# Four modulation rows of layer 1 computed as scaled-weight sums on VectorE

## The edit

Rows 2 to 5 of layer 1 are taken off PE's 32-column product. For each, DVE multiplies every 128 x 512 block of the weight (the contraction on partitions) by its partition's conditioning value and adds it into one of two 128 x 512 accumulators: 16 instructions a row, 64 in all. They are placed after DVE's work on items 6 to 15 in the numbers of `SUM_STEPS`. PE then sums the accumulators over partitions with a weight or a moving operand of ones: rows 3 to 5 become columns in `sum_columns`, after item 27; row 2, whose accumulator starts from the bias, is spread over all partitions in `sum_rows`, where the gate product stood. The slot plan sorts free slots by when they come free, and the slots of these units are freed by DVE's progress.

```diff
+    where_second = stream.index(("lora",))
+    def order(at):
+        u = stream[held[at]]
+        if u in early:
+            return 0, early.index(u)
+        if u in LATER:
+            return 2, LATER.index(u)
+        return 1, held[at]
     for n, u in enumerate(stream):
         expert = u[0] in ("gu", "down")
+        if n > where_second and (not expert or WORK_SLOT not in free):
+            free.sort(key=order)
...
+LATER = [("mod", 1, 1, 0), ("mod", 1, 1, 1), ("oin", "ckv"), ("oin", "ql"), ("mod", 1, 2, 0), ("mod", 1, 2, 1), ("oin", "qd"),
+         ("mod", 1, 3, 0), ("mod", 1, 3, 1), ("oin", "kd"), ("mod", 1, 4, 0), ("mod", 1, 4, 1), ("mod", 1, 5, 0), ("oin", "vd"), ("mod", 1, 5, 1),
+         ("lora",), ("wout", 1, 0), ("wout", 1, 1)]
...
-        MOD_ITEM = 16
-        MOD_BANK = (6, 6, 6, 6, 6, 6, 7, 6, 6, 6, 7, 7)
+        MOD_BANK = (6, 6, 6, 6, 6, 6, 7, 6)
...
+        SUMMED = [(1, 2), (1, 3), (1, 4), (1, 5)]
+        SUMS = [[MR[:, h, :] for h in (0, 1)], [B[:, 2048 + 512 * h:2560 + 512 * h] for h in (0, 1)],
+                [B[:, 3072 + 512 * h:3584 + 512 * h] for h in (0, 1)], [GB[:, 0, 512 * h:512 * h + 512] for h in (0, 1)]]
+        SUM_STEPS = {6: 4, 7: 4, 8: 8, 9: 5, 10: 5, 11: 10, 12: 5, 13: 8, 14: 8, 15: 7}
...
+            if u[0] == "mod" and u[1:3] in SUMMED:
+                return "sum_done", 4 * TAPS + 2 * KC * SUMMED.index(u[1:3]) + KC * (u[3] + 1)
...
-                if i == MOD_ITEM:
-                    mod_multiply(8)
-                elif i == MOD_ITEM + 4:
-                    mod_turn(8)
-                elif i == len(ITEMS):
-                    mod_multiply(9)
+                if i == len(ITEMS):
+                    sum_columns()
...
-                if i == 2:
-                    mod_turn(9)
-                if 8 <= i < 16:
-                    mod_in_attention(i - 8)
...
-                    gates("a1", 1, 2, (1,), (0, 1))
-                elif i == n_units + 1:
-                    mod_turn(10)
-        def attention_scalar(act, mod_copy, gate_rows):
+                    sum_rows()
...
+            def sum_columns():
+                pe.wait_ge(sem("mod_cols"), 8)
+                for j in (1, 2, 3):
+                    pe.wait_ge(sem("sum_done"), 4 * TAPS + 2 * KC * (j + 1))
+                    for k in range(KC):
+                        mm = pe.matmul(bank[7][:, 16 * j + 2 * k:16 * j + 2 * k + 2], SUMS[j][k // 4][:, P * (k % 4):P * (k % 4) + P],
+                                       C("ones").to_broadcast([P, 2]), start=True, stop=True)
+                mm.then_inc(sem("mod_turned"), 1)
+            def sum_rows():
+                pe.wait_ge(sem("sum_done"), 4 * TAPS + 2 * KC)
+                for h in range(2):
+                    pe.matmul(bank[h][:, :], C("ones").to_broadcast([P, P]), SUMS[0][h], start=True, stop=True).then_inc(sem("gate_mms"), 1)
...
-            pe.wait_ge(sem("mod_cols"), 12)
+            pe.wait_ge(sem("mod_cols"), 9)
...
+            def mod_sum(n):
+                j, k, h = n // (2 * KC), n // 2 % KC, n % 2
+                unit = where[("mod",) + SUMMED[j] + (k // 4,)]
+                if n == 0:
+                    dve.wait_ge(sem("brow_in"), 80)
+                if n % KC == 0:
+                    loaded(dve, unit)
+                if n >= 2:
+                    dve.wait_ge(sem("sum_done"), 4 * TAPS + n - 1)
+                w, c, acc = columns(unit, 1024 * (k % 4) + 512 * h, 512), cs[:, k, 1:2], SUMS[j][h]
+                if k == 0 and j:
+                    ins = ts(acc, w, c, None, ALU.mult)
+                else:
+                    ins = dve.scalar_tensor_tensor(out=acc, in0=w, scalar=c, in1=acc, op0=ALU.mult, op1=ALU.add)
+                ins.then_inc(sem("sum_done"), 1)
+            waiting, summed = None, 0
             for i, (kind, t, p) in enumerate(ITEMS):
-                if kind == "vd":
-                    continue
-                sums(i)
-                if waiting is not None:
-                    rows_of(waiting)
-                    waiting = None
-                if kind in ("kd", "qd"):
-                    rows_of(i)
-                else:
-                    waiting = i
+                if kind != "vd":
+                    sums(i)
+                    if waiting is not None:
+                        rows_of(waiting)
+                        waiting = None
+                    if kind in ("kd", "qd"):
+                        rows_of(i)
+                    else:
+                        waiting = i
+                for _ in range(SUM_STEPS.get(i, 0)):
+                    mod_sum(summed)
+                    summed += 1
...
-            mod_columns(8)
+            sum_columns()
...
+            def sum_columns():
+                r = R_MODB + 48 + 8 * 3
+                dve.wait_ge(sem("mod_turned"), 9)
+                tt(mods[:, 1, 3:6, :, :].rearrange("p v k s -> p (v k) s"), bank[7][:, 16:64].rearrange("p (k s) -> p k s", s=2),
+                   par[:, r:r + 24].unsqueeze(2).to_broadcast([P, 24, 2]), ALU.add).then_inc(sem("mod_cols"), 1)
...
+            pool.wait_ge(sem("mod_turned"), 8)
+            link(pool.memset(MR[:, :, :], 0.0))
+            pool.dma_start(MR[0:1, :, :].rearrange("p a d -> p (a d)"), a["mod_b"][1:2, 2 * D:3 * D]).then_inc(sem("brow_in"), 16)
```

More of the change, by code:

```diff
@@ L453, in generator_kernel, with project_pe @@
         BLOCKS = {"kd": 4, "qd": 4, "ckv": 1, "ql": 2, "qm": 3, "kvm": 3}
-        def project_pe(pe, loaded, mod_multiply, mod_turn):
+        def project_pe(pe, loaded, sum_columns):
             def source(i):
@@ L509, in project_pe, with attention_pe @@
                     source(i)
-                if i == MOD_ITEM:
-                    mod_multiply(8)
-                elif i == MOD_ITEM + 4:
-                    mod_turn(8)
-                elif i == len(ITEMS):
-                    mod_multiply(9)
+                if i == len(ITEMS):
+                    sum_columns()
                 if i >= 2:
                     turn(i - 2)
-        def attention_pe(pe, mod_turn, mod_in_attention, gates):
+        def attention_pe(pe, sum_rows):
             pe.wait_ge(sem("cols"), count(99, NORMED))
@@ L567, in turn_o @@
                     pe.wait_ge(sem("o_cols"), i)
-                else:
-                    pe.wait_ge(sem("mod_rows"), 10)
                 pe.transpose(bank[6][:, 0:P], OR[i % 2], ident).then_inc(sem("o_turned"), 1)
@@ L587, in attention_pe, with attention_scalar @@
                     pe.wait_ge(sem("exp_done"), n_units - 1)
-                    gates("a1", 1, 2, (1,), (0, 1))
-                elif i == n_units + 1:
-                    mod_turn(10)
-        def attention_scalar(act, mod_copy, gate_rows):
+                    sum_rows()
+        def attention_scalar(act, gate_rows):
             def cols(i):
@@ L619, in attention_scalar @@
             for i, (kind, t, p) in enumerate(ITEMS):
-                if i == MOD_ITEM + 1:
-                    mod_copy(8)
                 if i == 2:
@@ L646, in attention_scalar @@
                 cols(len(ITEMS) - i)
-            mod_copy(9)
             n_units = len(UNITS)
@@ L681, in attention_scalar @@
                     o_squares(i - 2)
-                if i == 12:
-                    mod_copy(10)
                 if i < n_units:
@@ L689, in attention_scalar @@
                     turned_probs(i - 1)
-                if i == n_units:
-                    mod_copy(11)
-                elif i == n_units + 1:
+                if i == n_units + 1:
                     gate_rows("a1", (1,), (0, 1))
@@ L1030, in mod_part @@
                 return mm
[L1032 to L1042, removed]
             def mod_turn(i):
-                pe.wait_ge(sem("mod_rows"), 12 if i >= 10 else i + 1)
+                pe.wait_ge(sem("mod_rows"), i + 1)
                 if i:
@@ L1197, in route @@
                 pe.wait_ge(sem("first_hot"), L + 1)
-                pe.wait_ge(sem("mod_cols"), (7, 12)[L])
+                pe.wait_ge(sem("mod_cols"), (7, 9)[L])
                 w = ST * c
@@ L1451, in _ @@
                 pe.wait_ge(sem(f"ht_{i}"), ht_before("a1", i) + 8)
-            project_pe(pe, loaded, mod_multiply, mod_turn)
-            attention_pe(pe, mod_turn, mod_in_attention, gates)
-            mod_turn(11)
+            project_pe(pe, loaded, sum_columns)
+            attention_pe(pe, sum_rows)
             pe.wait_ge(sem("o_cols"), len(UNITS))
             project_out(1, lambda k, j: oT[:, k, j * P:(j + 1) * P], (2, 3))
-            pe.wait_ge(sem("mod_cols"), 12)
+            pe.wait_ge(sem("mod_cols"), 9)
             turn_raw(1, 0)
@@ L1671, in _ @@
             hcols("a1", 1)
-            attention_scalar(act, mod_copy, gate_rows)
+            attention_scalar(act, gate_rows)
             square_rows("m1", (0,))
@@ L1681, in _, with attention_vector @@
             moe_scalar(act, 1, moe_gate_rows, hcols, experts)
-        def attention_vector(dve, link, mod_columns):
```

(35 more changed lines are left out.)

## The computation

```python
c_act, c_ctx_act = silu(c), silu(c_ctx)
for i in range(2):
    mod_l = (c_act @ mod_w[i] + mod_b[i]).reshape(b, 6, 1, d)      # mod_w[i]: 1024 x 6144
    mod_c = (c_ctx_act @ mod_w[i] + mod_b[i]).reshape(6, d)
    hl = modulate(rms_norm(xl, norm_g[i, 0]), mod_l[:, 0], mod_l[:, 1])
    # layer 0: conv and pooling mixer; layer 1: latent and differential attention
    xl = xl + mod_l[:, 2] * yl
    h2l = modulate(rms_norm(xl, norm_g[i, 1]), mod_l[:, 3], mod_l[:, 4])
    xl = xl + mod_l[:, 5] * moe(h2l, ...)                         # 32 experts, top 2
```

## Where the time went without the edit

| | us |
|---|---|
| three timed runs, median | 958.49 (957.53 to 961.4) |
| span of the profiled execution | 954.8 |
| PE busy | 851.6 (89%) |
| DVE busy | 323.4 (34%) |
| ACT busy / POOL busy | 170.0 / 170.5 |
| projection items 0 to 27 of layer 1 | about 500 to 617 |
| softmax units | about 618 to 688 |
| output projection | 688 to 716 |
| experts of layer 1, from the first gather's wait to the end | about 740 to 955 |

### Profiler output for the unedited kernel

The page is one execution under the profiler, slowest core; times in us unless marked ns, Lnnn a source line. Parts: engine busy times, 40 slices in busy tenths (PEclk is TensorE's granted clock), DMA queues, the critical chain, the costliest instruction groups (busy, mean ns, idle before and its releaser), DMA issues.

```text
span 954.8 us, 10284 instructions
## 1 busy us (share of the span) xinstructions
PE 851.6 (89%) x3887; PEld 376.0 (39%) x3887; DVE 323.4 (34%) x711; ACT 170.0 (18%) x419; POOL 170.5 (18%) x210
## 2 busy tenths in 40 slices
PE   4899999999999999868769999888899999779786
PEld 2444445447333333223257443354546333223222
DVE  1279997217111211111132441636405111011011
ACT  2301022115000000000042112445414000000000
POOL 2100391221220222220212211300110111011001
PEclk9899999999999999889969999999999999889898
DMA  9999454709999999999989024372657999999994
GB/s 362 408 414 388 152 211 186 300 35 324 328 407 405 372 400 375 420 400 417 374 361 387 1 100 165 135 307 107 281 230 265 381 406 409 418 418 425 413 418 180
DMA packets 33975, 298.00 MB, mean 312 GB/s; under 512 B 6560, under 2 KB 6866, under 8 KB 16252
## 3 DMA queue, kind: packets, MB, share of 16 engines
q1 hardware_dynamic: 26928, 283.26, 73.5%
q0 software_dynamic: 6912, 13.92, 4.1%
q10 hardware_dynamic: 76, 0.02, 0.0%
HBM read 293.66 MB, written 12.58 MB: 321 GB/s over the span
## 4 chain that ended last, share of the span: by engine, by line
PE 50%; DMA 21%; DVE 15%; issue 6%; ACT 3%; SPq 3%; PEld 2%; POOL 0%; another core or an unknown queue 0%; PEldq 0%; POOLq 0%; DVEq 0%
PE bank L1255 14%; DVE WORK L2156 9%; PE bank L473 9%; PE bank L1280 7%; DMA ring<-in_gu_pack 5%; PE bank L1405 5%; DMA B<-in_gu_pack 5%; DMA WORK<-in_gu_pack 4%; DMA ring<-in_win_pack 3%; PE bank L1133 3%; SPq L970 2%; PE bank L1352 2%; DVE small L1791 1%; PE bank L1029 1%; DMA h_rows<-B 1%
## 5 line engine op out<-in xcount | busy, mean ns | idle before, releaser
L1255 PE MATMUL bank<-ring,hT 128*64 128x512 f32 x688 | 210.5, 633 | 23.4 <-DMA ring<-in_gu_pack 16.6
L2070 DVE SCALAR_TENSOR_TENSOR hT<-hT,WORK,bank 128x256 f32<-128x256 f32 x34 | 16.3, 480 | 327.3 <-ACT hT L1556 327.3
L1255 PEld LDWEIGHTS bank<-ring,hT 128*64 128x64 f32 x688 | 62.1, 145 | 117.9 <-issue 117.7
L2156 DVE SCALAR_TENSOR_TENSOR WORK<-WORK,par 128x512 f32<-128x512 f32 x116 | 90.7, 861 | 0.0
L473 PE MATMUL bank<-ring,hT 128*128 128x512 f32 (+2 forms) x256 | 88.0, 499 | 0.7 <-ACT hT L1519 0.7
L1280 PE MATMUL bank<-ring,WORK 128*64 128x512 f32 x368 | 83.5, 595 | 1.6 <-ACT WORK L1561 1.6
L1255 PE MATMUL bank<-WORK,hT 128*64 128x512 f32 x128 | 59.8, 609 | 9.1 <-issue 7.6
L1561 ACT ACTIVATE WORK<-bank 128x256 f32<-128x256 f32 x34 | 13.1, 384 | 281.9 <-PE bank L1264 281.9
L1352 PE MATMUL bank<-hT,ring 128*128 128x512 f32 x128 | 58.4, 616 | 2.2 <-DMA ring<-in_win_pack 2.2
L473 PEld LDWEIGHTS bank<-ring,hT 128*128 128x128 f32 x256 | 46.0, 190 | 35.8 <-issue 34.0
L1029 PE MATMUL bank<-ring,cs 128*32 128x512 f32 x384 | 49.2, 638 | 9.5 <-DMA ring<-in_mod_pack 7.4
(11 more groups left out here) (297 smaller groups left out, 1039.1 us busy)
## 6 DMA issues: line engine op xcount, KB each, us to landing
ring<-in_gu_pack SPq DMA_DIRECT2D x38, 2048.0 KB, 22.3
ring<-in_mod_pack SPq DMA_DIRECT2D x24, 2048.0 KB, 12.8
ring<-in_down_pack SPq DMA_DIRECT2D x20, 2048.0 KB, 26.7
WORK<-in_gu_pack SPq DMA_DIRECT2D x6, 2048.0 KB, 32.7
ring<-in_wout_pack SPq DMA_DIRECT2D x4, 2048.0 KB, 15.7
ring<-in_gu_pack SPq DMA_DIRECT2D x8, 1024.0 KB, 28.0
ring<-in_win_pack SPq DMA_DIRECT2D x3, 2048.0 KB, 36.8
X<-in_gu_pack SPq DMA_DIRECT2D x3, 2048.0 KB, 30.3
```

The costliest lines, as they stand in the source:

```text
L1255: mm = pe.matmul(dst[ST * x:ST * x + ST, :], HG[L][s][:, k, :], columns(units[x], 512 * k, 512), start=k == 0, stop=k == KC - 1)
L2070: dve.scalar_tensor_tensor(out=T1[L][s], in0=SG[L][s], scalar=cwt[:, at:at + 1], in1=src[:, 0:DE], op0=ALU.mult, op1=ALU.mult).then_inc(se ...
L2156: ins = dve.scalar_tensor_tensor(out=acc, in0=src, scalar=w, in1=acc, op0=ALU.mult, op1=ALU.add)
```

## Expected

The prediction took the kernel as a relay: PE paces items 6 to 15, DVE and partners items 16 to 27 and the softmax units. +6 +1 -1.4 gave about +5.5, or 964 us; predicted 963.5, range 957 to 970.

## On the chip

Change in run time: +1.3%.

The changed kernel takes 970.62 us (median of four runs, 970.33 to 974.05), the kernel before 958.47 us in the same comparison. The ratio is 1.0128, 95% interval 1.0103 to 1.0152: 12 us slower.

What follows compares the result with a forecast made beforehand.

Steps and rivals of the forecast that it cites:

- The direction: Whole kernel: slower, by about 5.5 us; chances 0.50 slower, 0.37 within 0.5%, 0.13 faster.
- the loss of the products inside the softmax: Softmax stage on PE: the products removed there lay in PE's slack, so they were given no term in the sum.
- VectorE's backlog: DVE, items 6 to 15: 64 added sums, about 42 us, end near 599 us; later items 16 to 27 move about 6 us.
- PE's long projections do not stall: PE, long items up to 15: no stall from the added DVE work, since their turns lag two items.
- The 24 narrow matmuls: PE after item 27, replacing pair 9's 3.64 us: about 5.5 us at 0.95 us for four, 1 to 2 us more.
- Two turns of modulation rows leave the path: The two later turns on PE's path go away, saving about 0.9 and 0.5 us.
- The later stages shift as a whole: After the softmax: slots freed sooner gain nothing, as the ring was already full; what follows shifts as a whole.

## Review

### Why the prediction was wrong

The prediction forecast 963.5 us, 957 to 970; measured were 970.62. The direction was right, the size was less than half: it forecast 5 us more, measured were 12. The failed step is a term that the sum did not have, the clock of PE (TensorE). The sum took PE's speed as given: it counted its waits and narrow matmuls at the speed of the kernel before, and put the loss of the products inside the softmax at nothing, as they lay in PE's slack. What the runs showed in its place is some 7 us of lower clock.

- **VectorE's backlog, forecast as 6 us: nearly right, 5.1 us.** The 64 sums, 58 of them 0.66 us apart and six 0.44, do not fit beside VectorE's own work for the long attention projections, items 6 to 15. It was forecast to end near 599 us; VectorE came to item 16, the first of the short projections, at 596.92 us, 74.4 us after item 6, where the kernel before came to item 17 after 70.4, and PE idled for 10.19 us. After item 25 PE stood 6.8 us behind the kernel before (32.3 us from item 16's product instead of 25.5). With eleven useless matmuls keeping PE busy in that idle stretch (968.45 us in all) the clock stayed up and this shrank by 1.7 us; so 5.1 us are backlog and 1.7 are the clock.
- **PE's long projections do not stall, as their turns lag two items: right.** From 496 to 588 us PE was busy for 91.3 us before and after.
- **The 24 narrow matmuls that turn the accumulators into columns, forecast at 5.5 us in all: right at the upper clock only.** They took 7.9 us in the changed kernel and 5.5 with the clock up. The forecast counted 1 us of this as new, as they replace a product of 3.64 us that stood there; it is about 2. From where they start to the first scores it took 10.2 us instead of 5.4: at most 2.4 us are work, and at least 2.4 are clock, as the turns behind the block ran at the lower clock too (1.52 us instead of 0.88). The Trainium skill, "TensorE: Matmul & The Clock Gate", section "LDWEIGHTS (loading the stationary operand)", has the load time depend on the columns of the weight, about 107 ns for 128; an estimate from that page is 48 instructions of 107 ns, 5.1 us. The trace agrees: 5.5 us with the clock up, and there as in the changed kernel the weight loads were busy for the whole block.
- **Two turns of modulation rows leave the path, forecast at 1.4 us: 1.1 measured**, from the second pair of scores to the output projection (63.8 us instead of 64.9). No run took the turns alone.
- **The later stages shift as a whole: nearly right.** From the projection to the end it took 266.6 us before and 267.6 after.
- **The clock: missing from the sum.** The granted clock fell to 1.2 GHz from 594 to 604 and from 621 to 635 us. Besides the 1.7 and 2.4 us above, it cost the step from the first pair of scores to the second 2.75 us (8.26 instead of 5.51). That is at least 6.9 us of the 13.2 that lie between item 16 and the output projection in the profiled executions, which add up as 5.1 + 2.4 + 6.9 - 1.1 = 13.3. Without them the traces would leave some 6 us, near the 5.5 that were forecast.

So the main cause of the measured outcome has two halves: a serial delay of some 7.5 us from VectorE's backlog and the block, and some 6.9 us more in stretches where PE, after waiting or while loading weights for two columns, ran at 1.2 instead of 2.4 GHz. The first part is shown by moving both: three sums an item into VectorE's wait for POOL (GpSimd) and the narrow matmuls among the short projections brought the kernel from 970.62 to 963.15 us (ratio to before 1.0051, 1.0025 to 1.0077), and in the traces 9.5 of the 13.2 us went, the clock's share in them included. Either alone gave 2.7 and 3.3 us in its trace, where the clock then fell at other places, and its time is not told apart from the change's. The second part is shown from both sides. With both moves and seven useless matmuls on PE the kernel took 959.59 us (ratio 1.0012, 0.9995 to 1.0029). And with the kernel before left as it was, but the four products that the change takes off PE cut to a quarter, the clock fell between 617 and 627 and near 680 us, and the 2.8 us saved on the path came to nothing: 958.27 against 958.77 us (ratio 0.9996, 0.9977 to 1.0014). The change's gain was small to begin with, and as far as these two runs show, what it removed from PE was part of what held PE's clock.

Left open is which of these products matter, those among the items or those in the softmax, and why the clock fell at just these moments; they differ by some microseconds from kernel to kernel. In the changed kernel itself the clock stood at 1.00 from 636 to 700 us, though the softmax had lost its products there too. That the clock of the kernel before does not fall between 496 and 822 us rests on one trace; the mean granted clock of whole executions, 0.963 over thirteen of it, 0.959 over ten with the products cut and 0.951 over four of the changed kernel, only points the same way.

### What to carry to other kernels

Before moving work off a matmul engine that has slack, ask what its clock does when the slack widens: look at the granted clock in the stretches at the two ends of the move, and put the price of the lower level into the sum. Before giving work to an engine with a low busy share, add its own work and its waits over the very stretch, in program order; here 70 us of room had to take 74 us, and a wait for another engine inside it was room only once the work was placed there, and then for less than half of its length: six waits of 2.1 us gave 5.5 us. Here the sum over partitions with two moving columns cost what its weight loads cost, 5.5 us for 24 at the upper clock.

### What the runs showed of the hardware

The clock of TensorE can fall without a long pause. With the products cut it fell near 617 us, after 29 us in which PE was never idle for more than 1.35 us; in the changed kernel it fell 2 to 3 us into a block of matmuls with two moving columns, in which the weight load was busy without a gap for 7.9 us. The Trainium skill, "TensorE: Matmul & The Clock Gate", section "A second HAM failure mode: psum-queue depth-cycling", tells of a kernel whose frequent short idle times between groups of matmuls made the clock swing. The traces agree: the short items and the softmax are such stretches, and there the clock fell twice in the kernel with cut products, and again near 625 and 683 us in the one with load added ahead of them. But the kernel before had waits of the same kind there, up to 1.97 us, and its clock stood at 1.00, so such waits alone do not settle it.

GpSimd was slower beside VectorE's sums. Its two instructions for one item's reciprocal root took 0.20 and 1.64 us with VectorE idle, and 0.63 and 2.02 us while VectorE multiplied and added 128x512 blocks.

Useless work can pay: seven matmuls of 128x512, 6.4 us on PE in two places where it waited, took the kernel with both moves from 963.15 to 959.59 us, with its interval to the projection 2.0 us shorter. Against the kernel before the ratios are 1.0051 (1.0025 to 1.0077) and 1.0012 (0.9995 to 1.0029), which overlap at the edge; the first scores, 3.57 us and 1.98 us, do not.
